# Two of the last values' projections placed around the first attention scores of a fused decoder step

## Chip, cores and metric

One Trainium2 chip, all 8 of its cores, each with its own engines (TensorE or PE, VectorE or DVE, ScalarE or ACT, GpSimd or POOL, and SyncE or SP, which here only issues DMAs). Each core runs the same program on its own data. The metric is device time in microseconds of the slowest core. "Before" is the kernel without the change.

## The reference

One layer of a hybrid decoder: a prompt of 2048 positions and eight sample tokens (one for each core) go through the same weights. Cut to what matters here:

```python
h = _rmsnorm(x, lw['norm_pre_mix'])
u = h @ lw['w_in']
xl, gl, q, k, v = jnp.split(u, SPLITS, axis=-1)
...                                # RG-LRU branch from xl, gl
q1, q2, k1, k2 = rope(...)         # 4 heads, two 64-wide halves each
def probs(q, k):
    s = jnp.einsum('bqhd,bkhd->bhqk', q, k) * scale
    return jax.nn.softmax(jnp.where(mask, s, NEG_INF), axis=-1)
w = probs(q1, k1) - lam * probs(q2, k2)
o = jnp.einsum('bhqk,bkhe->bqhe', w, v)
...                                # norms, output projection, SwiGLU, gated input
```

All data is float32.

## The kernel before

**Tiling and stages.** Core c owns 256 prompt positions and one sample token. It projects keys, values and the recurrent input for all 2050 columns up to its own (zeros ahead of them), in five groups of 410 columns, and queries for its own 258 columns alone. Every matmul is done as three (`products`, line 163): both operands are kept as a rounded part ("hi", made by a ScalarE copy) and a rest ("lo", made by a VectorE or GpSimd subtraction), and hi·hi, hi·lo and lo·hi are added up in PSUM. A projection job of 410 columns thus is 8 blocks times 3 matmuls, 24 in all.

Three stages follow one another in each engine's program: `project` (line 379), `attend` (line 874) and `feed`. Each engine runs its own list in order. The orders are written out by hand, and semaphores tie the engines together: `job_done` counts projection jobs that TensorE has finished, `evacuated` those that ScalarE has copied out of PSUM, `own_done` and `own_taken` the same for the eight jobs of the core's own columns (four for queries, four for the gate of the recurrence).

**The end of `project`.** In the last group TensorE does the jobs of the recurrent input and the keys, then the eight own jobs (line 861 on), then four values' jobs, one for each head (`projection(LAST, j)`, line 870), into four PSUM banks `acc`. SyncE meanwhile stores the last keys to DRAM (line 492), and once the own jobs are done, which frees the memory, it loads head 0's earlier values (line 495), waits for the keys' store, loads head 0's keys in two halves of 1024 keys (line 499), a weight chunk, and then stores the four last values' blocks as ScalarE copies them (line 503).

ScalarE, from line 633 on, handles for h = 0 to 3 the copy of values' job h (lines 566 and 567: the sample's column, then the whole block). After h = 0 it also copies the tail of head 0's values (line 637). After h = 0 and after h = 1 it makes the hi part of one half of the first keys (line 641). VectorE makes their lo parts, half by half (line 817), as the last two instructions of its `project` list.

**The start of `attend`.** Attention runs in eight units (four heads, two tiles of 128 queries each); the work of a unit u on TensorE is `scores(u, 0)` and `scores(u, 1)` for the two halves of the keys (12 matmuls of 512 columns each, line 1238), transposes of values and weights, and the product with the values. Scores go to `s_ps`, two tensors of 1024 columns (one for each of the two softmaxes), the same two for both halves, so that `scores` waits for `max_done`: VectorE's masking of the half before (line 1120, two instructions of 1024 columns for a half, which also give the maxima). Where a head starts, `scores` also waits for the lo part of its half of the keys. TensorE's list waits for all values' copies (line 1324), then does `scores(0, 0)` and `scores(0, 1)`, and enters the loop over units, whose first entries are `scores(1, 0)`, the turning of the first values, and `scores(1, 1)`.

VectorE starts `attend` with the masks of unit 0. ScalarE starts it with the first exponential (line 1016), the copies of the turned values, the hi part of the second head's keys (line 1012; GpSimd makes the lo part, line 971) and the second exponential. SyncE starts it with the load of head 1's keys and values (lines 940, 946), the stores of the core's own keys and values, and three weight chunks.

The PSUM banks of `project` and `attend` are the same memory: `acc` lies under `s_ps`, `gate_ps` (two banks) under the banks of the transposes, and `norm_ps` under the bank of the values' product.

Of the kernel before, what the change touches and what calls it, by code (L numbers as in the profile page):

```python
# [177 lines left out]
def build(nc, io):  # L178
    with ExitStack() as stack:
# [124 lines left out]
        for b in range(2):  # L304
            if b == 1:
# [34 lines left out]
        k_raw, v_stage = late("k_columns", [P, HEADS, G]), late("v_columns", [P, HEADS, G])  # L340
        room.end = room2.end = late_at
        v_out = [sem(f"v_stored_{n}") for n in range(HEADS)]
        stages = [project(nc, io, sem, S, small, ones, ident, sp8, half_sp, neg_half_sp, half_b, eps, nlam, sub08, k_new, v_new, h_last, h_both,
                conv_both, hs, rope, room, hT, squares, x, k_f, kk, v_f, mask, k_raw, v_stage, q_raw, q_swap, q_cos, gl, qq, q8, idx, loaded, stored, keys_split, v_out, load_kept, split_hi, split_lo, split_lo_pool, lo_ready, blocks,
                w_lo, job_done, own_done, evacuated, own_taken, gl_used, q_new_ready, q_new, k_of_last)]
        mix, banks, attention = attend(nc, io, sem, S, ones, ident, eps, nlam, sub08, k_new, v_new, hs, rope, k_f, kk, v_f, vv, mask, v_out, k_raw, v_stage, conv_both, h_both, load_kept, weights, prob, qq, q8, idx, loaded, stored, keys_split, room2,
                     Space(nc, h_at[0], kept_at), kept_at, load_chunk, split_hi, split_lo, blocks, lo_ready, job_done, evacuated, gl_used, s_pe, mix_ready, max_done, q_new_ready, q_new)
# [31 lines left out]
def project(nc, io, sem, S, small, ones, ident, sp8, half_sp, neg_half_sp, half_b, eps, nlam, sub08, k_new, v_new, h_last, h_both,  # L379
# [20 lines left out]
    with ExitStack() as ctx:  # L400
# [23 lines left out]
        conv_ready, states_ready, k_new_ready = sem("conv_out_ready"), sem("states_out_ready"), sem("sample_kv_ready")  # L424


        starts = [[OWN * j - G * g for j in range(SEQ // OWN) if G * g <= OWN * j < G * g + G] for g in range(GROUPS)]
        starts_before = [sum(len(s) for s in starts[:g]) for g in range(GROUPS)]

        def project_sync(sp):  # L430
# [61 lines left out]
            sp.dma_start(io["kT"][:, :, LAST * G:].rearrange("h p t -> p h t"), k_raw[:]).then_inc(k_out, 16)  # L492
            sp.wait_ge(own_done, N_OWN)
            sp.wait_ge(v_out[0], 16 * LAST)
            sp.dma_start(v_f[0][:, 0:LAST * G], io["vT"][0, :, 0:LAST * G]).then_inc(loaded["values"], 16)
            sp.wait_ge(k_out, 16 * GROUPS)
            for half in range(2):
                k = slice(HALF_KEYS * half, HALF_KEYS * half + HALF_KEYS)
                sp.dma_start(k_f[:, k], io["kT"][0, :, k]).then_inc(keys_in[half], 16)
            load_kept(sp, C_OUT)  # L500
            for h in range(HEADS):
                sp.wait_ge(evacuated, k_of_last + h + 1)
                sp.dma_start(io["vT"][h, :, LAST * G:], v_stage[:, h]).then_inc(v_out[h], 16)
            sp.wait_ge(ident_in, 16)

        def project_gpsimd(pool):
# [22 lines left out]
        def project_scalar(act):  # L529
# [21 lines left out]
            def evacuate(g, j):  # L551
                n = N_KEPT * g + j
                act.wait_ge(job_done, n + 1)
                bank = acc[n % 4][:, 0:G]
                if j < LC:
                    wait_if_any(act, xc_ready, LC * (g - 1) + j + 1)
                    A.activation(xpad[:, j, TAPS - 1:], bank, ACT.Copy).then_inc(evacuated, 1)  # L557
                elif j < LC + HEADS:
                    if j == LC:
                        wait_if_any(act, k_out, 16 * g)  # L560
                    A.activation(k_raw[:, j - LC], bank, ACT.Copy).then_inc(evacuated, 1)
                else:
                    h = j - LC - HEADS
                    wait_if_any(act, v_out[h], 16 * g)
                    if g == LAST:
                        A.activation(v_new[:, h:h + 1], bank[:, SAMPLE:SAMPLE + 1], ACT.Copy)
                    A.activation(v_stage[:, h], bank, ACT.Copy).then_inc(evacuated, 1)

            def gates(g, c):
# [60 lines left out]
                    A.activation(gl[:, j - HEADS], bank, ACT.Gelu_apprx_tanh).then_inc(own_taken, 1)  # L630
            act.wait_ge(q_rot, 1)
            A.activation(qq[:, 0], q_raw[:], ACT.Copy).then_inc(q_hi, 1)
            for h in range(HEADS):
                evacuate(LAST, LC + HEADS + h)
                if h == 0:
                    act.wait_ge(evacuated, k_of_last + 1)
                    A.activation(v_f[0][:, LAST * G:], v_stage[:, 0, 0:SAMPLE], ACT.Copy).then_inc(loaded["values_tail"], 1)
                if h < 2:
                    act.wait_ge(keys_in[h], 16)
                    k = slice(HALF_KEYS * h, HALF_KEYS * h + HALF_KEYS)  # L640
                    A.activation(kk[:, 0, k], k_f[:, k], ACT.Copy).then_inc(keys_split[0], 1)

        def project_vector(dve):
            V = nc.vector
# [174 lines left out]
        def project_tensor(pe):  # L819
# [41 lines left out]
            for j in range(N_OWN):  # L861
# [3 lines left out]
                else:  # L865
                    pe.wait_ge(own_taken, j - 3)
                products(nc, acc[j % 4][:, 0:NOWN], KD, blocks(N_KEPT + j), lambda k, part: hT[LAST % 2][:, part, k, OWN_AT:]).then_inc(own_done, 1)
            for j in range(LC + HEADS, N_KEPT):
                pe.wait_ge(own_taken, N_OWN - 3 + j - LC - HEADS)
                projection(LAST, j)  # L870
    return project_sync, project_gpsimd, project_scalar, project_vector, project_tensor


def attend(nc, io, sem, S, ones, ident, eps, nlam, sub08, k_new, v_new, hs, rope, k_f, kk, v_f, vv, mask, v_out, k_raw, v_stage, conv_both, h_both, load_kept, weights, prob, qq, q8, idx, loaded, stored, keys_split, room, own_room, mix_at,
           load_chunk, split_hi, split_lo, blocks, lo_ready, job_done, evacuated, gl_used, s_pe, mix_ready, max_done, q_new_ready, q_new):


    mix = nc.alloc_sbuf_tensor_at("mixed", [P, KD, 2, NOWN], F32R, offset=mix_at)
# [23 lines left out]
    with ExitStack() as ctx:  # L902
# [34 lines left out]
        def attend_sync(sp):  # L937
# [8 lines left out]
                sp.dma_start(v_f[h % 2][:], io["vT"][h, :, 0:SEQ]).then_inc(v_in, 16)  # L946

            load_k(1)
            load_v(1)
            sp.dma_start(io["k_own"], k_raw[:, :, OWN_AT:]).then_inc(stored["k"], 16)  # L950
            for n in range(C_OUT + 1, IN_PLACE):
# [52 lines left out]
        def attend_scalar(act):  # L1004
# [58 lines left out]
            for s in range(UNITS):  # L1063
                h = s // TILES + 1
                if s % TILES == 1 and h < HEADS:
                    keys_hi(h, 1)
                exponentials(s, 0)
                for v in values_at(2 * s):
                    values_taken(*v)
                if s >= 2:  # L1070
# [155 lines left out]
        def attend_tensor(pe):  # L1226
# [35 lines left out]
            def values(u, part):  # L1262
                pe.wait_ge(w_taken, 4 * u + part + 1)
                pe.wait_ge(v_taken, 4 * (u // TILES) + part + 1)
                if part == 0:
                    wait_if_any(pe, o_ready, u)
                for j in range(4):
                    t = 4 * part + j
                    ins = T.matmul(o_ps, wT[:, part, j * P:j * P + P], vv[:, t], start=t == 0, stop=t == KEYS - 1)  # L1269
                ins.then_inc(pv_done, 1)  # L1270
# [50 lines left out]
                    ins = T.transpose(s_ps[pair][:, n * P:n * P + P], o[:, UNITS // 2 * pair + n], ident[:])  # L1321
                ins.then_inc(heads_turned, 1)

            pe.wait_ge(evacuated, N_KEPT * GROUPS)
            scores(0, 0)
            scores(0, 1)
            for s in range(UNITS):
                if s + 1 < UNITS:
                    scores(s + 1, 0)
# [497 lines left out]
```

## Time and profile before

| what | us |
|---|---|
| median of three runs | 749.66 (749.38 to 749.75) |
| the profiled execution's own time | 747.6 |
| its span on the slowest core (core 1), first to last instruction | 745.8 |
| spans of the eight cores in it | 739.3 to 745.8 |

The rows are of one profiled execution; times in them are microseconds from the start of the span, on core 1 unless another core is named. L168 is line 168 of the kernel. A row of a timeline is: start, duration, engine, line, operation, output<-input with shapes, count of instructions merged in the row, and in brackets how long the engine sat idle before it and what ended that. SPq is SyncE's queue of DMA issues. Outputs named `acc` are projections, `scores_ps` the attention scores, `keys_split` the hi or lo part of the keys, `chunk_maxima` what the masking leaves.

### The profile page before, as it was taken

What the parts mean: (1) busy time and instruction counts of PE and PEld (TensorE: products, weight loads), DVE (VectorE), ACT (ScalarE), POOL (GpSimd) and SP (SyncE); (2) the same over time, 40 slices, a digit from 0 to 9 for tenths busy, and PEclk for the clock granted to TensorE, in tenths of its full rate; (3) what the DMA queues carried; (4) which work ended last, traced back from release to release, by engine and by line L of the source; (5) the groups of instructions that cost most, each with busy time, mean ns of one, the idle gap of its engine ahead of it and who ended that gap; (6) DMA issues with size and microseconds to landing.
All of it is one profiled execution on the core that took longest, in us unless ns stands there. A gap on an engine that the chain in (4) does not pass through costs nothing.

```text
span 745.8 us, 11231 instructions; the slowest of 8 cores (739.3 to 745.8 us)
## 1 busy us (share of the span) xinstructions
PE 684.5 (92%) x4482; PEld 636.5 (85%) x4482; DVE 500.4 (67%) x745; ACT 419.8 (56%) x637; POOL 92.9 (12%) x50
## 2 busy tenths in 40 slices
PE   3999899999999999979688899969999999999993
PEld 0879798998998998979467789959999999999893
DVE  3879973955865774682489783467777677644764
ACT  5598359439529618723477786445444544544462
POOL 0025303003003000001168300003000000000110
PEclk8899999999999999999699899998999999999998
DMA  8900380283271157335884021242555555665421
GB/s 228 332 10 1 46 130 40 46 120 134 46 96 75 34 62 176 91 53 164 200 239 167 1 85 58 61 152 85 170 172 196 176 192 174 211 209 177 135 85 58
DMA packets 31428, 91.15 MB, mean 122 GB/s; under 512 B 4688, under 2 KB 12112, under 8 KB 30480
## 3 DMA queue, kind: packets, MB, share of 16 engines
q1 hardware_dynamic: 30736, 88.33, 43.5%
q0 software_dynamic: 640, 2.10, 0.8%
q8 instruction: 36, 0.59, 0.3%
q14 instruction: 16, 0.13, 0.1%
HBM read 78.71 MB, written 10.53 MB: 120 GB/s over the span
## 4 chain that ended last, share of the span: by engine, by line
PE 66%; DVE 18%; ACT 8%; DMA 4%; issue 3%; POOL 1%; SPq 1%; POOLq 0%; ACTq 0%; DVEq 0%
PE acc L168 27%; PE scores_ps L168 18%; PE turned L168 10%; PE scores_ps L1238 3%; PE out_ps L1269 3%; DMA x<-x 3%; DVE scores L1120 2%; DVE weights L289 2%; PE turned L1248 2%; PE gates L833 2%; DVE x L652 2%; ACT weights L283 1%; DVE normed L658 1%; DVE softmax_difference L1140 1%; DVE states L696 1%
## 5 line engine op out<-in xcount | busy, mean ns | idle before, releaser
L168 PEld LDWEIGHTS acc<-normed,weights_kept 128*128 128x128 f32 x1056 | 191.2, 191 | 20.1 <-issue 5.6
L168 PE MATMUL acc<-normed,weights_kept 128*128 128x410 f32 (+1 forms) x1056 | 200.5, 349 | 7.5 <-DVE weights_kept L289 4.2
L289 DVE TENSOR_TENSOR weights<-weights_raw,weights 128x1024 fp32r<-128x1024 f32 x80 | 100.4, 1257 | 74.8 <-ACT weights L283 74.5
L168 PE MATMUL acc<-normed,weights 128*128 128x410 f32 (+1 forms) x576 | 106.8, 345 | 6.9 <-DVE normed L658 6.6
L168 PEld LDWEIGHTS acc<-normed,weights 128*128 128x128 f32 x576 | 103.3, 193 | 11.2 <-issue 7.2
L283 ACT ACTIVATE weights<-weights_raw 128x1024 fp32r<-128x1024 f32 x80 | 84.0, 1051 | 34.1 <-PE scores_ps L168 15.3
L168 PE MATMUL scores_ps<-normed_own,weights 128*128 128x258 f32 x768 | 93.7, 282 | 0.0
L168 PEld LDWEIGHTS scores_ps<-normed_own,weights 128*128 128x128 f32 x768 | 92.6, 189 | 0.1
L168 PE MATMUL turned<-normed_own,weights 128*128 128x258 f32 x480 | 63.1, 291 | 4.9 <-DVE normed_own L1605 3.5
L168 PEld LDWEIGHTS turned<-normed_own,weights 128*128 128x128 f32 x480 | 61.0, 197 | 7.0 <-issue 3.2
L1120 DVE CUSTOM_DVE_ANT_0 scores<-scores_ps,mask 128x1024 f32<-128x1024 f32 x32 | 37.9, 1222 | 25.1 <-PE scores_ps L1238 24.2
L168 PE MATMUL scores_ps<-feed_forward,weights 128*128 128x258 f32 x396 | 48.0, 283 | 0.7 <-DVE feed_forward L1618 0.7
L168 PEld LDWEIGHTS scores_ps<-feed_forward,weights 128*128 128x128 f32 x396 | 47.6, 189 | 0.9 <-DVE feed_forward L1618 0.9
L512 POOL TENSOR_TENSOR squares<-squares 128x1640 f32<-128x1640 f32 (+1 forms) x8 | 23.5, 2938 | 187.7 <-ACT squares L538 187.4
L1516 ACT ACTIVATE feed_forward_f<-gate_normed 128x258 f32<-128x258 f32 x22 | 9.3, 421 | 65.0 <-DVE gate_normed L1629 65.0
L1238 PE MATMUL scores_ps<-keys_split,queries 64*128 64x512 f32 x192 | 32.0, 473 | 11.3 <-DVE chunk_maxima L1120 9.1
L665 DVE SCALAR_TENSOR_TENSOR convolved<-xl_behind_its_past,small_constants,convolved 128x410 f32<-128x410 f32 x60 | 38.8, 646 | 2.1
L557 ACT ACTIVATE xl_behind_its_past<-acc 128x410 f32<-128x410 f32 x20 | 10.3, 513 | 52.1 <-PE acc L168 52.0
L1016 ACT ACTIVATE scores<-scores,minus_maximum 128x2048 f32<-128x2048 f32 x16 | 32.0, 2001 | 11.7 <-DVE minus_maximum L1128 11.7
L1269 PEld LDWEIGHTS out_ps<-values,weights_T 128*128 128x128 f32 x256 | 33.5, 211 | 3.6 <-issue 3.1
L1238 PEld LDWEIGHTS scores_ps<-keys_split,queries 64*128 64x128 f32 x192 | 20.5, 218 | 18.6 <-DVE chunk_maxima L1120 7.6
L652 DVE SCALAR_TENSOR_TENSOR x<-x,small_constants,rstd 128x410 f32<-128x410 f32 x40 | 25.0, 692 | 16.8 <-ACT rstd L544 16.6
(244 smaller groups left out, 947.1 us busy)
## 6 DMA issues: line engine op xcount, KB each, us to landing
weights_raw<-weights SPq DMA_DIRECT2D x80, 512.0 KB, 3.7
weights_kept_raw<-weights SPq DMA_DIRECT2D x24, 512.0 KB, 12.7
x<-x SPq DMA_DIRECT2D x20, 410.0 KB, 13.5
scratch_vT<-v_columns SPq DMA_DIRECT2D x20, 205.0 KB, 6.0
scratch_kT<-k_columns SPq DMA_DIRECT2D x5, 820.0 KB, 12.8
keys<-scratch_kT SPq DMA_DIRECT2D x3, 1024.0 KB, 7.2
values_T<-scratch_vT SPq DMA_DIRECT2D x3, 1024.0 KB, 12.1
rope_tables<-rope SPq DMA_DIRECT2D x5, 410.0 KB, 13.7
```

The lines of the kernel that those rows point to most:

```text
L168: ins = nc.tensor.matmul(out, lhs(k, a), rhs(k, b), start=first and k == 0 and i == 0, stop=last and k == n - 1 and i == 2)
L283: nc.scalar.activation(kept_slot(n)[:, 0], raw[n % RAWS][:], ACT.Copy).then_inc(w_hi, 1)
L289: nc.vector.tensor_tensor(w[:, 1], whole, w[:, 0].bitcast(F32), ALU.subtract).then_inc(w_lo, 1)
L512: nc.gpsimd.tensor_tensor(a[:, 0:half], a[:, 0:half], a[:, half:2 * half], ALU.add).then_inc(halved, 1)
L652: ins = V.scalar_tensor_tensor(x[g % 2][:, k], x[g % 2][:, k], gain[:, k:k + 1], rstd[:], ALU.mult, ALU.mult)
L665: link(V.scalar_tensor_tensor(y, xpad[:, c, j:j + G], conv_w[:, c, j:j + 1], y, ALU.mult, ALU.add))
L833: ins = T.matmul(gate_ps[h][:, 0:G], gate_w[rows, c], xc[rows, (LC * g + c) % XC], start=True, stop=True)
L1016: A.activation(prob[u % 2][:, c], prob[u % 2][:, c], ACT.Exp, bias=nm[:, u % 2, c:c + 1], scale=QSCALE, accum_out=ls[:, u % 2, c:c + 1]).t ...
L1120: V.tensor_tensor_reduce(out=prob[u % 2][:, c, k], in0=s_ps[c][:], in1=mask[:, km], scale=1.0, scalar=-BIG, op0=ALU.add, op1=ALU.max, accu ...
L1238: ins = T.matmul(s_ps[c][:, 512 * n:512 * n + 512], qq[rows, a, h, t * P:t * P + P], kk[rows, b, half * 1024 + 512 * n:half * 1024 + 512 * ...
L1248: ins = T.transpose(wt_ps[n % 2][:, j * P:j * P + P], src[:, (4 * key[2] + j) * P:(4 * key[2] + j + 1) * P], ident[:])
L1269: ins = T.matmul(o_ps, wT[:, part, j * P:j * P + P], vv[:, t], start=t == 0, stop=t == KEYS - 1)
```

## The change

The four last values' jobs become three helpers that are written in `project` and handed to `attend`, and are called one by one from the engines' lists. Job 0 stays ahead of the first scores; job 1 stands between the two halves of unit 0's scores; jobs 2 and 3 follow the second half. They go into four different banks (`acc[0]`, the two gates' banks and the norm's), so that only job 0's lies under a scores' tensor. On ScalarE the copies of jobs 0 to 2 stay in `project`, each ahead of the copy of the keys' half as before, and the copy of the values' tail moves behind the first keys' half; the copy of job 3 moves behind the first exponential. On SyncE the first half of the keys is loaded after the store of the fourth group and without waiting for that of the last one; the second half still waits for it; the values of head 0 come after both; and the store of the last head's values moves behind the load of head 1's keys. The long signatures, through which the helpers are handed over, are left out:

```diff
+        value_banks = [acc[0], gate_ps[0], gate_ps[1], norm_ps]
+        def last_values(pe, h):
+            w = blocks(LC + HEADS + h)
+            if h == 0:
+                pe.wait_ge(own_taken, HEADS + 1)
+            elif h == 1:
+                pe.wait_ge(gates_used, LC * GROUPS)
+                pe.wait_ge(std_ready, GROUPS)
+            products(nc, value_banks[h][:, 0:G], KD, w, lambda k, part: hT[LAST % 2][:, part, k]).then_inc(job_done, 1)
+        def last_values_taken(act, h):
+            act.wait_ge(job_done, N_KEPT * LAST + LC + HEADS + h + 1)
+            wait_if_any(act, v_out[h], 16 * LAST)
+            nc.scalar.activation(v_new[:, h:h + 1], value_banks[h][:, SAMPLE:SAMPLE + 1], ACT.Copy)
+            nc.scalar.activation(v_stage[:, h], value_banks[h][:, 0:G], ACT.Copy).then_inc(evacuated, 1)
+        def store_last_values(sp, h):
+            sp.wait_ge(evacuated, k_of_last + h + 1)
+            sp.dma_start(io["vT"][h, :, LAST * G:], v_stage[:, h]).then_inc(v_out[h], 16)
...
@@ project_sync
             sp.wait_ge(own_done, N_OWN)
             sp.wait_ge(v_out[0], 16 * LAST)
-            sp.dma_start(v_f[0][:, 0:LAST * G], io["vT"][0, :, 0:LAST * G]).then_inc(loaded["values"], 16)
-            sp.wait_ge(k_out, 16 * GROUPS)
+            sp.wait_ge(k_out, 16 * LAST)
             for half in range(2):
                 k = slice(HALF_KEYS * half, HALF_KEYS * half + HALF_KEYS)
+                if half:
+                    sp.wait_ge(k_out, 16 * GROUPS)
                 sp.dma_start(k_f[:, k], io["kT"][0, :, k]).then_inc(keys_in[half], 16)
+            sp.dma_start(v_f[0][:, 0:LAST * G], io["vT"][0, :, 0:LAST * G]).then_inc(loaded["values"], 16)
             load_kept(sp, C_OUT)
-            for h in range(HEADS):
-                sp.wait_ge(evacuated, k_of_last + h + 1)
-                sp.dma_start(io["vT"][h, :, LAST * G:], v_stage[:, h]).then_inc(v_out[h], 16)
+            for h in range(HEADS - 1):
+                store_last_values(sp, h)
...
@@ project_scalar
-            for h in range(HEADS):
-                evacuate(LAST, LC + HEADS + h)
-                if h == 0:
-                    act.wait_ge(evacuated, k_of_last + 1)
-                    A.activation(v_f[0][:, LAST * G:], v_stage[:, 0, 0:SAMPLE], ACT.Copy).then_inc(loaded["values_tail"], 1)
+            for h in range(HEADS - 1):
+                last_values_taken(act, h)
                 if h < 2:
                     act.wait_ge(keys_in[h], 16)
                     k = slice(HALF_KEYS * h, HALF_KEYS * h + HALF_KEYS)
                     A.activation(kk[:, 0, k], k_f[:, k], ACT.Copy).then_inc(keys_split[0], 1)
+                if h == 0:
+                    act.wait_ge(evacuated, k_of_last + 1)
+                    A.activation(v_f[0][:, LAST * G:], v_stage[:, 0, 0:SAMPLE], ACT.Copy).then_inc(loaded["values_tail"], 1)
...
@@ project_tensor
-            for j in range(LC + HEADS, N_KEPT):
-                pe.wait_ge(own_taken, N_OWN - 3 + j - LC - HEADS)
-                projection(LAST, j)
+            last_values(pe, 0)
...
@@ attend_sync
             load_k(1)
+            store_last_values(sp, HEADS - 1)
             load_v(1)
...
@@ attend_scalar
                 exponentials(s, 0)
+                if s == 0:
+                    last_values_taken(act, HEADS - 1)
                 for v in values_at(2 * s):
                     values_taken(*v)
...
@@ attend_tensor
             def values(u, part):
                 pe.wait_ge(w_taken, 4 * u + part + 1)
                 pe.wait_ge(v_taken, 4 * (u // TILES) + part + 1)
+                if part == 0 and u == 0:
+                    pe.wait_ge(evacuated, N_KEPT * GROUPS)
...
-            pe.wait_ge(evacuated, N_KEPT * GROUPS)
+            pe.wait_ge(own_taken, 2 * HEADS)
+            pe.wait_ge(evacuated, k_of_last + 1)
             scores(0, 0)
+            last_values(pe, 1)
             scores(0, 1)
+            last_values(pe, 2)
+            last_values(pe, 3)
+            pe.wait_ge(evacuated, k_of_last + 3)
             for s in range(UNITS):
```

## Rows read from the trace of the kernel before

**Rows 1.** The chain that ended last, its shares of the span by engine.

```profile
PE 66%; DVE 18%; ACT 8%; DMA 4%; issue 3%; POOL 1%; SPq 1%; POOLq 0%; ACTq 0%; DVEq 0%
```

**Rows 2.** Timeline of TensorE on core 1, own projections to unit 1's scores.

```profile
320.25 6.05 PE L168 MATMUL acc<-normed,weights_kept 128*128 128x258 f32 x48 [2.09 <-DVE weights_kept L289]
328.42 25.57 PE L168 MATMUL acc<-normed,weights_kept 128*128 128x258 f32 x144 [2.11 <-DVE weights_kept L289]
354.65 1.64 PE L1238 MATMUL scores_ps<-keys_split,queries 64*128 64x512 f32 x12 [0.67 <-ACT v_columns L567]
358.96 2.54 PE L1238 MATMUL scores_ps<-keys_split,queries 64*128 64x512 f32 x12 [2.67 <-DVE chunk_maxima L1120]
363.89 2.93 PE L1238 MATMUL scores_ps<-keys_split,queries 64*128 64x512 f32 x12 [2.40 <-DVE chunk_maxima L1120]
...
369.29 2.93 PE L1238 MATMUL scores_ps<-keys_split,queries 64*128 64x512 f32 x12 [0.57 <-DVE chunk_maxima L1120]
```

**Rows 3.** Timeline of ScalarE on core 1, values' and keys' copies to unit 2.

```profile
340.50 0.17 ACT L566 ACTIVATE sample_v<-acc 128x1 f32<-128x1 f32 x1 [3.16 <-PE acc L168]
...
343.49 1.06 ACT L641 ACTIVATE keys_split<-keys 128x1024 fp32r<-128x1024 f32 x1 [1.84 <-DMA keys<-scratch_kT]
345.01 0.17 ACT L566 ACTIVATE sample_v<-acc 128x1 f32<-128x1 f32 x1 [0.46 <-PE acc L168]
...
354.62 1.28 ACT L1016 ACT_TABLE_LOAD   x1
364.26 2.00 ACT L1016 ACTIVATE scores<-scores,minus_maximum 128x2048 f32<-128x2048 f32 x1 [8.37 <-DVE minus_maximum L1128]
...
369.24 1.05 ACT L1012 ACTIVATE keys_split<-keys 128x1024 fp32r<-128x1024 f32 x1
...
390.41 1.06 ACT L1012 ACTIVATE keys_split<-keys 128x1024 fp32r<-128x1024 f32 x1
```

**Rows 4.** Timeline of VectorE on core 1, second keys' subtraction and first masks.

```profile
346.56 1.23 DVE L817 TENSOR_TENSOR keys_split<-keys,keys_split 128x1024 fp32r<-128x1024 f32 x1 [0.75 <-ACT keys_split L641]
356.44 1.23 DVE L1120 CUSTOM_DVE_ANT_0 scores<-scores_ps,mask 128x1024 f32<-128x1024 f32 x1 [8.64 <-PE scores_ps L1238]
...
357.58 1.22 DVE L1120 CUSTOM_DVE_ANT_0 scores<-scores_ps,mask 128x1024 f32<-128x1024 f32 x1
```

**Rows 5.** Timeline of SyncE's DMA issues on core 1.

```profile
335.99 0.33 SPq L495 DMA_DIRECT2D values_T<-scratch_vT  x1
336.82 0.79 SPq L499 DMA_DIRECT2D keys<-scratch_kT  x2
...
355.04 0.38 SPq L940 DMA_DIRECT2D keys<-scratch_kT  x1
...
379.22 0.33 SPq L940 DMA_DIRECT2D keys<-scratch_kT  x1
```

**Rows 6.** DMA issues, 290 to 400 us: count, KB each, median us to landing.

```profile
keys<-scratch_kT SPq DMA_DIRECT2D x3, 1024.0 KB, 7.2
...
values_T<-scratch_vT SPq DMA_DIRECT2D x1, 820.0 KB, 5.6
```

**Rows 7.** Stretches on core 1: busy us by engine, then PEclk, DMA share, GB/s.

```profile
364.00:367.00 3.00, 3.00 (x13) 1.96 (x14) 0.34 (x3) 2.10 (x2) 0.00 (x0) 0.50 0.94 186
...
377.00:379.30 2.30, 0.81 (x8) 0.57 (x7) 2.30 (x5) 2.30 (x4) 2.20 (x1) 1.00 0.24 13
```

**Rows 8.** Timeline of TensorE on core 0, own products and unit 0, 1 scores.

```profile
320.41 7.54 PE L168 MATMUL acc<-normed,weights_kept 128*128 128x258 f32 x48 [2.09 <-DVE weights_kept L289]
...
357.62 1.64 PE L1238 MATMUL scores_ps<-keys_split,queries 64*128 64x512 f32 x12 [2.67 <-DVE chunk_maxima L1120]
361.72 2.12 PE L1238 MATMUL scores_ps<-keys_split,queries 64*128 64x512 f32 x12 [2.46 <-DVE chunk_maxima L1120]
```

More of the change, by code:

```diff
@@ L342, in build @@
         v_out = [sem(f"v_stored_{n}") for n in range(HEADS)]
-        stages = [project(nc, io, sem, S, small, ones, ident, sp8, half_sp, neg_half_sp, half_b, eps, nlam, sub08, k_new, v_new, h_last, h_both,
+        projection, last = project(nc, io, sem, S, small, ones, ident, sp8, half_sp, neg_half_sp, half_b, eps, nlam, sub08, k_new, v_new, h_last, h_both,
                 conv_both, hs, rope, room, hT, squares, x, k_f, kk, v_f, mask, k_raw, v_stage, q_raw, q_swap, q_cos, gl, qq, q8, idx, loaded, stored, keys_split, v_out, load_kept, split_hi, split_lo, split_lo_pool, lo_ready, blocks,
-                w_lo, job_done, own_done, evacuated, own_taken, gl_used, q_new_ready, q_new, k_of_last)]
+                w_lo, job_done, own_done, evacuated, own_taken, gl_used, q_new_ready, q_new, k_of_last)
+        stages = [projection]
         mix, banks, attention = attend(nc, io, sem, S, ones, ident, eps, nlam, sub08, k_new, v_new, hs, rope, k_f, kk, v_f, vv, mask, v_out, k_raw, v_stage, conv_both, h_both, load_kept, weights, prob, qq, q8, idx, loaded, stored, keys_split, room2,
-                     Space(nc, h_at[0], kept_at), kept_at, load_chunk, split_hi, split_lo, blocks, lo_ready, job_done, evacuated, gl_used, s_pe, mix_ready, max_done, q_new_ready, q_new)
+                     Space(nc, h_at[0], kept_at), kept_at, load_chunk, split_hi, split_lo, blocks, lo_ready, job_done, evacuated, gl_used, s_pe, mix_ready, max_done, q_new_ready, q_new, last, own_taken, k_of_last)
         stages.append(attention)
@@ L564, in evacuate @@
                     wait_if_any(act, v_out[h], 16 * g)
-                    if g == LAST:
-                        A.activation(v_new[:, h:h + 1], bank[:, SAMPLE:SAMPLE + 1], ACT.Copy)
                     A.activation(v_stage[:, h], bank, ACT.Copy).then_inc(evacuated, 1)
@@ L867, in project_tensor @@
                 products(nc, acc[j % 4][:, 0:NOWN], KD, blocks(N_KEPT + j), lambda k, part: hT[LAST % 2][:, part, k, OWN_AT:]).then_inc(own_done, 1)
-            for j in range(LC + HEADS, N_KEPT):
-                pe.wait_ge(own_taken, N_OWN - 3 + j - LC - HEADS)
-                projection(LAST, j)
-    return project_sync, project_gpsimd, project_scalar, project_vector, project_tensor
+            last_values(pe, 0)
+    return (project_sync, project_gpsimd, project_scalar, project_vector, project_tensor), (last_values, last_values_taken, store_last_values)
 def attend(nc, io, sem, S, ones, ident, eps, nlam, sub08, k_new, v_new, hs, rope, k_f, kk, v_f, vv, mask, v_out, k_raw, v_stage, conv_both, h_both, load_kept, weights, prob, qq, q8, idx, loaded, stored, keys_split, room, own_room, mix_at,
-           load_chunk, split_hi, split_lo, blocks, lo_ready, job_done, evacuated, gl_used, s_pe, mix_ready, max_done, q_new_ready, q_new):
+           load_chunk, split_hi, split_lo, blocks, lo_ready, job_done, evacuated, gl_used, s_pe, mix_ready, max_done, q_new_ready, q_new, last, own_taken, k_of_last):
+    last_values, last_values_taken, store_last_values = last
     mix = nc.alloc_sbuf_tensor_at("mixed", [P, KD, 2, NOWN], F32R, offset=mix_at)
```

## The prediction

> **What bounds the kernel now.** I read the chain that ended last first, for which engine it runs through; then TensorE's timeline from the own projections to the third group of scores, on the slowest core; then ScalarE's, VectorE's and SyncE's timelines of the same stretch, for what is issued in which order; last the DMA landings, the clock by stretch, and another core. TensorE carries 66% of the chain and VectorE 18% [rows 1], so a wait put into TensorE's order here moves the end. The reader should see three waits in TensorE's rows: 0.67 us before the first scores (for ScalarE's copy of the last values), 2.67 us before the second half and 2.40 us before the next unit's first half, both for VectorE's masking [rows 2]. The change wants to lay the last values' jobs over such waits. It should also be seen that the keys' copies and splits (ScalarE 343.49, VectorE's second at 346.56) are over some 7 us before the first scores at 354.65 [rows 2 to 4]: today they run beside the values' jobs and cost nothing.
>
> **The change part by part.** The work of TensorE is the same: four values' jobs of 24 products, three groups of scores, only in another order. A job takes 4.51 us (the copies of two jobs start at 340.50 and 345.01) [rows 3], a group of scores 1.64 us at full clock [rows 2]. So the sum is made of waits, old and new, and of the clock.
>
> *Waits removed.* The 0.67, the 2.67 and the 2.40 [rows 2]: the fourth job's bank is no scores' bank, so nothing waits for its copy before the scores of unit 1; the masks of the second half lie beside the third and fourth jobs (9.0 us against some 2.5). Together 5.74 us off.
>
> *New wait 1, before the first half's scores.* They wait for the split of the first keys, which now has one job to hide behind. When job 0 ends, ScalarE first copies its values, then the first keys; VectorE subtracts; then the scores can start. The same chain stands in today's trace for job 1 and the second keys: from the values' copy at 345.01 to the end of VectorE's subtraction, 346.56 + 1.23 = 347.79, is 2.78 us [rows 3, 4]. With some 0.15 for the hand-over at either end: 2.95 us.
>
> *New wait 2, before the second half's scores.* On ScalarE the copy of the second keys stands behind the copy of job 1's values, and job 1 stands behind the first scores on TensorE. So the second keys, though they landed long before, begin only when job 1 ends: again 2.78 us to the split. On VectorE both subtractions stand ahead of the first mask, in program order, so the masks of the first half can't start earlier either; and the second scores write into the banks that these masks read. From the first mask's start to the second scores is 358.96 − 356.44 = 2.52 us today [rows 2, 4]. Wait 2 is 2.78 + 2.52 + 0.05 = 5.35 us. The job between the halves hides nothing: what it was to cover starts when it ends.
>
> Waits together: 2.95 + 5.35 − 5.74 = **+2.56 us**.
>
> *Loads.* The first keys are issued when the own projections end (335.99) instead of 336.82, and ahead of the values [rows 5]. They are needed when ScalarE has copied job 0's values, some 5.1 us after that issue. The 820 KB of values landed 5.6 us after the same issue [rows 6]; these 512 KB are less, so the wait grows by 0 to 0.5 us; I take 0, as less should land before more. Behind 820 KB, as today, they came at 343.49, 6.7 us after their issue [rows 3, 5]: the far bound, 1.6 us. The second keys and the values are needed many us later: 0.
>
> *The last store on SyncE.* The fourth values' store moves behind the second head's keys, whose load now goes out when the third values are copied instead of at 355.04 [rows 5]. It takes 7.2 us to land [rows 6]; ScalarE turns to these keys 2.42 us after unit 1's first scores end (369.24 against 363.89 + 2.93) [rows 2, 3]. From the third copy to there lie about a job less 0.7, a group of scores and that 2.42, 7.9 us: hidden by 0.7. Behind the fourth store are queued the second head's values, the own keys and values and three weight chunks; they go out 11.2 us later against the scores (1.0 us before unit 1's first scores end, instead of 366.82 − 354.6 = 12.2). The DMA engines were 94% busy with them at 364 to 367 and quiet again (24%) by 377 [rows 7], 2.2 us before the third head's keys are issued (379.22), which ScalarE needs at 390.41: 11.2 us, so 4.0 of slack [rows 3, 5, 6]. The block's end moves by 11.2 us at most, and by 4.0 if all the 7.2 of the second head's keys, now ahead of it, come off. Less the quiet 2.2 and the slack, ScalarE stalls between 0 and 5.0 us there. I take 0, since that load shared the engines with the block before; the rest is a rival.
>
> *The fourth values' copy on ScalarE* stands behind the first exponential. That (2.00) and its table load (1.28) [rows 3] lie between the third copy and the fourth job's end, 3.3 of 3.9 us: 0. Behind it are queued the turned values, the second head's keys and the second exponential; if it came late all would.
>
> *The clock.* On core 1 the scores took 2.54, 2.93 and 2.93 us instead of 1.64 [rows 2], as the grant stood at 0.50 (1.2 GHz) [rows 7]: 3.48 us lost. It fell after the wait of 2.67, and rose only after several dense us. On core 0 the same groups took 1.64 and 2.12: 0.5 lost [rows 8]. By such rows, three on each core, the eight cores lost 0.5 to 3.5, in the mean 1.7. What a wait costs when a dense run follows stands earlier: after one of 2.09 us core 0 needed 7.54 us for the 48 own products that took core 1 6.05 [rows 2, 8]: 1.5 us. The new waits (2.95 and 5.35) are both longer than that one, and dense jobs follow. I charge 1.5 each, 3.0 us; the bounds are 0 and about 3.5 (what core 1 lost in the series of waits). The Trainium skill, "TensorE: Matmul & The Clock Gate", in "HAM oscillation — how this bites in real kernels", speaks against this change: idle stretches between bursts put the engine back to its half clock and each burst begins slow. By that rule both waits are charged, as here; without it only +2.56 less the old loss would stand.
>
> *Sum.* On core 1: 2.56 + 3.0 − 3.48 = +2.1 us, so the profiled execution's own time, 747.6, would become 749.7. It lies 2.06 under the median of the runs, 749.66. With the mean loss of the cores: 2.56 + 3.0 − 1.7 = +3.9. The slowest core decides, and it is likelier one that lost much; I take **+3.0** between them, 749.66 + 3.0 = **752.7 us**. Nothing behind gives it back: later work waits for TensorE and VectorE in their order, so the shift goes through to the end.
>
> **Rivals.**
> 1. *The clock pays for the waits: no change.* If TensorE keeps 2.4 GHz from job 0 to unit 2's scores, core 1 has 2.56 − 3.48 = −0.9: 748.7 us. It decides where the new loss falls under 3.48 − 2.56 = 0.9 us. For it: the waits now stand between dense jobs, not between short scores, and the first wait of 2.09 us left core 1 at full clock. Against it: 5.35 us is twice any wait of this stretch. With one slow stretch of 1.5 it is +0.6, 750.2. Both together 0.17.
> 2. *The stores collide.* If the third head's keys come late by the half of those 5.0 us, 2.5 more: 755.2. For it: a busy block moves towards that load and the gathers of the sample's pages. Against it: SyncE is free to issue the block at once. 0.17.
> 3. *The change does what it seems made for.* Were the second keys copied while job 1 runs, wait 2 would be gone: 752.7 − 5.35 = 747.3. ScalarE's order in the code excludes it, unless the profile's end of job 1 lies later than the engine's own. 0.05.
> 4. *The early load does nothing for the time*: the scores wait for ScalarE's order, not for the DMA. This is part of the forecast; if the half lands at its far bound, 1.6 more, 754.3.
>
> **How the numbers follow.** The forecast with rival 4 has 0.61, at 751.2 to 754.6. The range reaches down to rival 1 with one slow stretch, 749.5, and up past rival 2 and the higher clock loss, 756.5; left out are rival 3, rival 1 at its full size and the collision at its worst, about 0.18 in all. A measurement of this kernel tells some 0.2%, 1.5 us, from no change. Slower by more: 0.61 nearly whole and rival 2, 0.75. Within: most of rival 1, 0.17. Faster by more: rival 3 and what rival 1 has under 748.2, 0.08.
>
> **What would show it.** Right: the first scores wait some 3 us for VectorE's split of the keys, with ScalarE's keys' copy directly behind its copy of job 0; the second scores wait some 5.3 us for a mask's maxima; no wait ahead of unit 1's first scores; the granted clock at 0.50 for part of job 1 and of the third job. Wrong: a second wait under 3 us; scores waiting for a DMA; ScalarE waiting for keys at unit 2; a clock of 1.00 from the first wait to unit 1. The forecast falls if unit 1's first scores end less than 32 us after the own projections do on the slowest core: it is 30.9 now (366.82 − 335.99), 31.3 by the waits at full clock, and 34.3 with the 3.0.

## The result, and the profile after

| | us |
|---|---|
| changed kernel, median of four runs | 764.46 (760.12 to 768.28) |
| kernel before, beside it | 749.52 |
| ratio | 1.020, 95% interval 1.0156 to 1.0244 |
| the profiled execution of the changed kernel | 760.12; span of its slowest core (core 7) 758.3 |

The change costs about 15 us, in the direction of the forecast (752.7) and far beyond its range (up to 756.5). Ratios and intervals, here and below, are of executions in the faster of the kernel's two states alone, and so differ a little from the quotients of the medians. The rows below are of the changed kernel, core 7. The lines have moved: scores are L1263, masks L1145, the first keys' copies L660 and splits L839, the later heads' L1035 and L994, the values' copies L443 and L444. Jobs 1 and 2 appear as `gates`, job 3 as `norm_sums`, after the banks.

Timeline of TensorE:

```profile
342.52 2.93 PE L1263 MATMUL scores_ps<-keys_split,queries 64*128 64x512 f32 x12 [3.02 <-DVE keys_split L839]
345.38 6.12 PE L168 MATMUL gates<-normed,weights_kept 128*128 128x410 f32 x24
356.75 2.93 PE L1263 MATMUL scores_ps<-keys_split,queries 64*128 64x512 f32 x12 [5.24 <-DVE chunk_maxima L1145]
359.60 5.86 PE L168 MATMUL gates<-normed,weights_kept 128*128 128x410 f32 x24
365.30 4.68 PE L168 MATMUL norm_sums<-normed,weights_kept 128*128 128x410 f32 x24
369.91 1.67 PE L1263 MATMUL scores_ps<-keys_split,queries 64*128 64x512 f32 x12
...
378.26 1.70 PE L1263 MATMUL scores_ps<-keys_split,queries 64*128 64x512 f32 x12 [1.10 <-DVE chunk_maxima L1145]
...
407.56 2.93 PE L1263 MATMUL scores_ps<-keys_split,queries 64*128 64x512 f32 x12 [10.28 <-POOL keys_split L994]
```

This is to be read against [rows 2]. The two new waits stand where they were expected, 3.02 and 5.24 us, and unit 1's first scores (369.91) wait for nothing. The last row was not expected: 10.28 us ahead of the first scores of unit 4, for GpSimd's split of the third head's keys. Timelines of ScalarE and then of VectorE, against [rows 3, 4]:

```profile
339.54 0.17 ACT L443 ACTIVATE sample_v<-acc 128x1 f32<-128x1 f32 x1 [3.17 <-PE acc L168]
339.61 0.51 ACT L444 ACTIVATE v_columns<-acc 128x410 f32<-128x410 f32 x1
340.06 1.06 ACT L660 ACTIVATE keys_split<-keys 128x1024 fp32r<-128x1024 f32 x1
...
351.54 0.17 ACT L443 ACTIVATE sample_v<-gates 128x1 f32<-128x1 f32 x1 [9.99 <-PE gates L168]
351.61 0.51 ACT L444 ACTIVATE v_columns<-gates 128x410 f32<-128x410 f32 x1
352.00 1.06 ACT L660 ACTIVATE keys_split<-keys 128x1024 fp32r<-128x1024 f32 x1
...
404.01 1.06 ACT L1035 ACTIVATE keys_split<-keys 128x1024 fp32r<-128x1024 f32 x1 [11.51 <-DMA keys<-scratch_kT]
```

```profile
353.09 1.23 DVE L839 TENSOR_TENSOR keys_split<-keys,keys_split 128x1024 fp32r<-128x1024 f32 x1 [10.71 <-ACT keys_split L660]
354.23 1.22 DVE L1145 CUSTOM_DVE_ANT_0 scores<-scores_ps,mask 128x1024 f32<-128x1024 f32 x1
```

The second keys' copy stands behind job 1's values (352.00 behind 351.61), the mask behind the split (354.23 behind 353.09): wait 2 is that chain. At 404.01 ScalarE has waited 11.51 us for a DMA. SyncE's issues, against [rows 5]:

```profile
366.52 0.38 SPq L962 DMA_DIRECT2D keys<-scratch_kT  x1
370.62 0.32 SPq L448 DMA_DIRECT2D scratch_vT<-v_columns  x1
370.98 0.43 SPq L968 DMA_DIRECT2D values_T<-scratch_vT  x1
371.45 0.66 SPq L973 DMA_DIRECT2D k_own<-k_columns  x1
372.16 2.30 SPq L267 DMA_DIRECT2D weights_kept_raw<-weights  x3
374.50 3.06 SPq L977 DMA_DIRECT2D v_own<-v_columns  x4
...
382.51 0.33 SPq L962 DMA_DIRECT2D keys<-scratch_kT  x1
```

The third head's keys go out at 382.51, right behind the block that waited for the fourth values' copy. DMA issues from 382 to 410 us (count, KB each, median us to landing), and stretches (busy us by engine, PEclk, DMA share, GB/s):

```profile
keys<-scratch_kT SPq DMA_DIRECT2D x1, 1024.0 KB, 21.5
values_T<-scratch_vT SPq DMA_DIRECT2D x1, 1024.0 KB, 23.6
pages_k<-cache_k,page_rows POOLq DMA_INDIRECT x4, 9.6
```

```profile
356.70:359.60 2.90, 2.85 (x12) 1.97 (x12) 0.00 (x0) 0.00 (x0) 0.00 (x0) 0.50 0.00 0
...
382.00:386.00 4.00, 3.18 (x26) 2.84 (x27) 3.43 (x6) 2.96 (x5) 3.30 (x4) 1.00 1.06 147
...
398.00:402.00 4.00, 0.00 (x0) 0.00 (x0) 0.00 (x0) 0.00 (x0) 0.00 (x0) 0.70 0.99 282
```

The keys took 21.5 us to land, against 7.2 in [rows 6], with the DMA engines full from their issue on, and from 398 to 402 us no engine computes at all. The block's first load and its last store, as issues and to landing, on core 1 of the kernel before and on core 7 of the changed one (the issue of its first load, 370.98, is shown above):

```profile
355.46 0.46 SPq L946 DMA_DIRECT2D values_T<-scratch_vT  x1
...
364.77 0.62 SPq L956 DMA_DIRECT2D h_out<-states_out  x1
h_out<-states_out SPq DMA_DIRECT2D x1, 4.0 KB, 15.9
```

```profile
378.29 0.57 SPq L979 DMA_DIRECT2D h_out<-states_out  x1
h_out<-states_out SPq DMA_DIRECT2D x1, 4.0 KB, 22.7
```

So the block's last store landed 1.5 us after the third head's keys went out before (364.77 + 15.9 against 379.22), and 18.5 us after it now (378.29 + 22.7 against 382.51).

**The balance.** Two rows of the kernel before, unit 2's and unit 4's first scores on its core 1 (TensorE's timeline):

```profile
374.77 1.66 PE L1238 MATMUL scores_ps<-keys_split,queries 64*128 64x512 f32 x12 [0.65 <-DVE chunk_maxima L1120]
...
394.53 1.66 PE L1238 MATMUL scores_ps<-keys_split,queries 64*128 64x512 f32 x12
```

From the end of the own projections (335.99 before, 335.03 after) to unit 2's first scores it is 43.2 instead of 38.8 us, 4.4 more; from there to unit 4's 29.3 instead of 19.8, 9.5 more. With the 1.0 us by which core 7's own projections end earlier that is 13.0 at unit 4, and 12.5 in the spans (758.3 against 745.8). So on these cores a third of the loss lies ahead of unit 2, where the forecast put all of it, and two thirds lie between unit 2 and unit 4, where the third head's keys come late.

### The profile page after: what moved, and what is told of

Same layout as the page of the kernel before. It is cut to its first block, busy times and chain, and to the rows that moved or that the text cites. A ratio compares the mean times of both kernels' runs of the same rounds, so it can differ in the third digit from the quotient of the medians.

```text
span 758.3 us, 11233 instructions; the slowest of 8 cores (751.2 to 758.3 us)
## 1 busy us (share of the span) xinstructions
PE 687.4 (91%) x4482; PEld 639.1 (84%) x4482; DVE 500.3 (66%) x745; ACT 419.5 (55%) x637; POOL 92.5 (12%) x50
## 4 chain that ended last, share of the span: by engine, by line
PE 68%; DVE 13%; ACT 8%; DMA 6%; issue 2%; POOL 2%; POOLq 0%; SPq 0%; ACTq 0%; DVEq 0%
PE acc L168 29%; PE scores_ps L168 17%; PE turned L168 9%; DMA keys<-scratch_kT 4%; PE out_ps L1296 2%; PE scores_ps L1263 2%; PE gates L855 2%; DVE weights L289 2%; PE gates L168 2%; DVE scores L1145 2%; PE turned L1273 1%; ACT weights L283 1%; DVE x L674 1%; DMA x<-x 1%; DVE softmax_difference L1165 1%
## 5 line engine op out<-in xcount | busy, mean ns | idle before, releaser
L168 PEld LDWEIGHTS acc<-normed,weights_kept 128*128 128x128 f32 x984 | 179.2, 192 | 17.4 <-issue 5.6
L168 PE MATMUL acc<-normed,weights_kept 128*128 128x410 f32 (+1 forms) x984 | 188.2, 350 | 5.1 <-DVE weights_kept L289 2.7
L1263 PE MATMUL scores_ps<-keys_split,queries 64*128 64x512 f32 x192 | 30.5, 454 | 25.0 <-DVE chunk_maxima L1145 11.7
L1145 DVE CUSTOM_DVE_ANT_0 scores<-scores_ps,mask 128x1024 f32<-128x1024 f32 x32 | 37.9, 1222 | 20.2 <-PE scores_ps L1263 19.3
L1263 PEld LDWEIGHTS scores_ps<-keys_split,queries 64*128 64x128 f32 x192 | 19.9, 210 | 31.3 <-POOL keys_split L994 12.1
L687 DVE SCALAR_TENSOR_TENSOR convolved<-xl_behind_its_past,small_constants,convolved 128x410 f32<-128x410 f32 x60 | 38.8, 646 | 2.1
L1296 PE MATMUL out_ps<-values,weights_T 128*128 128x128 f32 x256 | 34.5, 290 | 0.2 <-ACT weights_T L1046 0.2
## 6 DMA issues: line engine op xcount, KB each, us to landing
weights_kept_raw<-weights SPq DMA_DIRECT2D x24, 512.0 KB, 12.5
```

The costliest lines, as they stand in the source:

```text
L168: ins = nc.tensor.matmul(out, lhs(k, a), rhs(k, b), start=first and k == 0 and i == 0, stop=last and k == n - 1 and i == 2)
L687: link(V.scalar_tensor_tensor(y, xpad[:, c, j:j + G], conv_w[:, c, j:j + 1], y, ALU.mult, ALU.add))
L1145: V.tensor_tensor_reduce(out=prob[u % 2][:, c, k], in0=s_ps[c][:], in1=mask[:, km], scale=1.0, scalar=-BIG, op0=ALU.add, op1=ALU.max, accu ...
L1263: ins = T.matmul(s_ps[c][:, 512 * n:512 * n + 512], qq[rows, a, h, t * P:t * P + P], kk[rows, b, half * 1024 + 512 * n:half * 1024 + 512 * ...
```

## The experiments

Eleven kernels. Ratios are to the kernel before, run on the same chip beside them (749.9 us in the first group, 748.4 in the second, 750.5 in the third). "Wait for keys" is ScalarE's for the third head's keys, over the eight cores; in the changed kernel it is 5.5 to 12.0 us.

| kernel | median us | ratio, 95% interval | wait for keys, us |
|---|---|---|---|
| early_block | 753.42 | 1.0055 (1.0028 to 1.0083) | none |
| keys_first | 756.75 | 1.0089 (1.0059 to 1.0119) | 5.3 to 13.3 |
| both | 750.94 | 1.001 (0.998 to 1.004) | 0.4 to 4.8 on seven cores |
| late_block | 756.30 | 1.0086 (1.0059 to 1.0113) | 1.4 to 11.9 |
| load_alone | 748.56 | 0.9993 (0.9974 to 1.0013) | none |
| pages_late | 764.47 | 1.0207 (1.0171 to 1.0242) | 4.0 to 8.4 |
| defer_alone | 754.78 | 1.0074 (1.0046 to 1.0101) | none |
| both_defer | 746.97 | 0.9965 (0.994 to 0.999) | none |
| two_ahead | 744.06 | 0.9895 (0.9857 to 0.9934) | none |
| before_defer | 749.49 | 1.000 (0.9976 to 1.0024) | none |
| small_late | 764.34 | 1.0174 (1.0129 to 1.0219) | 5.6 to 13.3 |

Theory A: the transfers queued behind the last values' stores collide with the third head's keys. Theory B: the two waits and the clock ahead of unit 1. Rivals C: the gathers of the sample's pages do it; D: the wait for keys only shows what was lost earlier.

**early_block**, the changed kernel with SyncE's order altered:

```diff
-            for h in range(HEADS - 1):
+            for h in range(2):
                 store_last_values(sp, h)
...
             load_k(1)
-            store_last_values(sp, HEADS - 1)
-            load_v(1)
             sp.dma_start(io["k_own"], ...)
             for n in range(C_OUT + 1, IN_PLACE):
                 load_kept(sp, n)
+            store_last_values(sp, 2)
+            load_v(1)
+            store_last_values(sp, 3)
```

> The changed kernel with SyncE's order altered alone: head 1's keys, the own keys' store and the three weight chunks are issued after the second values' store instead of behind the third and fourth. Theory A (transfers queued behind the last values' stores reach into the load of head 2's keys): ScalarE's wait for those keys (11.5 us) and TensorE's before unit 4's second scores... that is, the 10.3 us wait for GpSimd's split, fall under 2 us, and the time falls by 8 to 10, to 754 to 757. Rival C (the gathers of the sample's pages hold the keys up, whatever stands behind the stores): the wait stays at 6 to 10 us and the time at 760 or more. Rival D (the time is lost in the two new waits and the slow clock ahead of unit 1, the wait for keys is only what is left over): the wait goes, but the time falls by less than 3.

The wait is gone on every core, and the median is 11 us under the changed kernel's. Waits 1 and 2 are as they were (2.96 and 5.25 on its core 0). What is left over the kernel before, 0.55%, is theory B's part. The median is 0.6 us under the expected span; D falls; C in its whole form falls too, as the gathers stayed.

**late_block**, the kernel before with one wait added:

```diff
             load_k(1)
+            sp.wait_ge(s_done, 6)
             load_v(1)
```

> The kernel before with one wait added on SyncE: head 1's values and all that is queued behind them are issued only when unit 1's first scores have ended, some 11 us later than before; the order of the values' jobs, of the keys and of all engines' work stays. Theory A: ScalarE waits 4 to 11 us for head 2's keys and the time is 754 to 760. Rival C and rival D: no wait of over 1 us there, 749 to 751.

This alone makes the wait for the third head's keys, and a loss of 6.4 us, without any of the changed order. SyncE's issues, TensorE and ScalarE of its core 4:

```profile
356.26 0.38 SPq L940 DMA_DIRECT2D keys<-scratch_kT  x1
367.45 0.32 SPq L946 DMA_DIRECT2D values_T<-scratch_vT  x1
```

```profile
404.78 2.93 PE L1239 MATMUL scores_ps<-keys_split,queries 64*128 64x512 f32 x12 [10.43 <-POOL keys_split L972]
```

```profile
401.24 1.06 ACT L1013 ACTIVATE keys_split<-keys 128x1024 fp32r<-128x1024 f32 x1 [11.47 <-DMA keys<-scratch_kT]
```

On this core the same two waits as in the changed kernel, 10.43 and 11.47. Two cores waited only 1.4, below the 4 expected. That the later block makes the wait for those keys is thus shown from both sides: early_block takes it away, late_block makes it.

**keys_first**, the changed kernel with ScalarE's order altered:

```diff
                 last_values_taken(act, h)
-                if h < 2:
-                    act.wait_ge(keys_in[h], 16)
-                    k = slice(HALF_KEYS * h, HALF_KEYS * h + HALF_KEYS)
+                for half in range(2 if h == 0 else 0):
+                    act.wait_ge(keys_in[half], 16)
+                    k = slice(HALF_KEYS * half, HALF_KEYS * half + HALF_KEYS)
                     A.activation(kk[:, 0, k], k_f[:, k], ACT.Copy).then_inc(keys_split[0], 1)
```

> The changed kernel with ScalarE's order altered alone: both halves of the first keys are copied directly behind the copy of values' job 0. Theory B (wait 2 comes from ScalarE's order): TensorE's wait before the second half's scores (5.24 us) falls under 0.5 us, the wait before the first scores stays near 3, unit 1's first scores end 5 to 7 us earlier after the own projections than the 36.6 us of the changed kernel. By theory A the wait for head 2's keys stays at some 10 us, so the time is 757 to 760. If the second wait had another cause (masks or banks) it stays at 2.4 or more and the time at 762 or more.

Timeline of TensorE on its core 4:

```profile
342.89 2.93 PE L1263 MATMUL scores_ps<-keys_split,queries 64*128 64x512 f32 x12 [2.96 <-DVE keys_split L839]
345.75 4.96 PE L168 MATMUL gates<-normed,weights_kept 128*128 128x410 f32 x24
350.64 1.66 PE L1263 MATMUL scores_ps<-keys_split,queries 64*128 64x512 f32 x12
...
400.85 2.93 PE L1263 MATMUL scores_ps<-keys_split,queries 64*128 64x512 f32 x12 [12.05 <-POOL keys_split L994]
```

Wait 2 is gone, and with it the second slow stretch: the scores at 350.64 take 1.66. The order of two copies on ScalarE made it. The first wait alone put the first scores to 2.92 us or more on every core. Unit 1's first scores end 28.4 us after the own projections in the mean of the cores, against 35.0 in the changed kernel and 30.0 before. The wait for keys stays, and the time is at the expected lower end.

**both**, the two alterations together.

> The two alterations together. If A and B are separate and add up: 764.5 - 9 - 6 = 749.5, with waits of 3 us before the first scores and none of over 2 us at head 2's keys; as waits of 5.7 us are gone against 3 new, 745 to 750. If they share a cause, no more than the larger alone: 754 or more.

750.94: together they gain some 14 us on the changed kernel, less than the 11.0 and 7.7 that they gain alone, and the time is just above the expected 745 to 750: no better than the kernel before. Seven cores still wait up to 4.8 us for the third head's keys. On core 0 these go out 22.2 us behind the second head's keys, where it was 27.5 in early_block, with the same transfers between them.

**defer_alone**, the changed kernel with the stores of the own outputs moved (1 MB in rows of 1032 bytes, and 16 KB in rows of under 128); **small_late** moves the 16 KB alone:

```diff
-            sp.dma_start(io["k_own"], ...)          # and v_own, conv_out, h_out
...
+            load_k(2)
+            load_v(2)
+            sp.dma_start(io["k_own"], ...)          # and v_own, conv_out, h_out
+            load_k(3)
+            load_v(3)
```

> The changed kernel with the stores of the own keys and values and of the two small outputs moved behind the loads of head 2's keys and values; the values of head 1 and the weight chunks stay late. Theory A says that the bytes in front count: about a third of them are gone, so the wait of ScalarE for head 2's keys falls from 11.5 to 3 to 7 us and the time to 756 to 760. If it is the weights and the values alone the wait stays at 9 or more; if it is the small rows of these stores alone the wait goes, and the time falls to 753 to 755.

> The changed kernel with the two small outputs alone (12 and 4 KB, rows of under 128 bytes) moved behind the loads of head 2's keys and values; the own keys and values, 1 MB in rows of 1032 bytes, stay in front. If the 1 MB counts: ScalarE's wait for head 2's keys stays at 6 us or more on most cores, and the time at 761 or more. If the tiny rows count: the wait falls under 3 us and the time to 753 to 757.

Without these stores in front the wait is gone altogether, where 3 to 7 us were to be left if their share of the bytes counted; the values and the weights stayed late and did no harm by themselves. With the 16 KB alone moved nothing changes, so it is the 1 MB of own keys and values that does it here. But early_block leaves half of that MB (the own values) and the second head's values late, and has no wait either. So getting either part of the block out of the way is enough, and no single transfer is shown to be the cause. Whether the bytes of these stores, their short rows or that they are writes makes them dear was not separated.

**pages_late**, the changed kernel with the eight gathers behind GpSimd's split of the third head's keys.

> The changed kernel with GpSimd's eight gathers of the sample's pages moved behind its split of head 2's keys. Theory A in its narrow form (only what is queued ahead on SyncE's own queue counts): head 2's keys still land 19 us or more after their issue and ScalarE waits 8 us or more. Rival C in part (the gathers share the engines with that queue and make the wait long): landing in 12 to 17 us, ScalarE's wait 3 to 7 us. Rival C whole: the wait gone. The time is no measure here, since the gathers' own users come later.

In between. On its core 7 the keys went out at 384.82 and ScalarE got them after a wait of 5.87:

```profile
401.96 1.06 ACT L1035 ACTIVATE keys_split<-keys 128x1024 fp32r<-128x1024 f32 x1 [5.87 <-DMA keys<-scratch_kT]
```

From the keys' issue to ScalarE's copy it is 17.1 us here instead of 21.5, and in the mean of the cores 17.2 instead of 21.0 (on core 0 it hardly moves, 18.5 and 18.7). The mean wait is 6.6 instead of 9.3. The gathers take their part, under a third; most of the wait is there without them. The Trainium skill, "DMA: Bandwidth & Descriptors", in "Issuing engines are not separate DMA queues", says that transfers issued by different engines run on the same sixteen DMA engines and interleave. The shorter landing without the gathers agrees with it.

**load_alone**, the kernel before with the early load alone (the change's hunk for the keys and values, without the stores').

> The kernel before with the early load alone: the first half of the keys goes out without waiting for the last keys' store, the values behind both halves; jobs, copies and stores stay. By the prediction's step (the keys are split long before the scores) it is worth nothing: the same time as before within 0.2%, with ScalarE's first copy of the keys 1 to 3 us earlier. If the order of these loads had a part in the lost time, 1 us or more slower.

No change, and ScalarE's first copy of the keys is free to start as soon as the values' tail is done (340.53 on its core 1). In the old order of the jobs, where the split keys have some 7 us to spare, the part is inert; no run takes it out of the changed kernel.

**both_defer**, `both` with the own stores moved as in defer_alone, and **before_defer**, the kernel before with that move alone.

> SyncE's early order, both keys' copies behind values' job 0, and the stores of the own keys and values and the small outputs behind the loads of head 2's keys and values. In the run with the first two alone ScalarE still waited 0.4 to 4.8 us for head 2's keys on most cores. If that is all that kept it from beating the kernel before, these waits go and the time is 744 to 748. If the clock or another wait has taken the place, 749 or more.

> The kernel before with the stores of the own keys and values and of the two small outputs moved behind the loads of head 2's keys and values, all else as it was. It has no wait for head 2's keys to lose, so theory A says no change within 0.3%, and what the best versions gain is from the order of the jobs. If it gains 2 us or more, their gain is from the stores.

both_defer is 0.35% under the kernel before, before_defer equals it. So the stores' move gains nothing by itself. With `both` at 1.001, the jobs' order shows a gain only when these stores are out of the way.

**two_ahead**, both_defer with job 1 ahead of the first scores:

```diff
             last_values(pe, 0)
+            last_values(pe, 1)
...
             scores(0, 0)
-            last_values(pe, 1)
+            last_values(pe, 2)
             scores(0, 1)
-            last_values(pe, 2)
             last_values(pe, 3)
```

> The version of the last run (SyncE's early order, both keys' copies behind values' job 0, own stores behind head 2's keys) with job 1 moved ahead of the first scores, job 2 between the halves and job 3 behind the second. If the waits are what the theory says, none is left: the keys' split of 2.8 us lies beside job 1, the masks of 2.4 beside jobs 2 and 3; TensorE goes from the own projections to unit 1's first scores in 4 x 4.5 + 3 x 1.65 = 23 us without a wait of over 0.5, against 28.8 and more before. The time is 5 to 8 us under the kernel before: 741 to 744. Rival: the clock or the DMAs take it back, 746 or more, with a wait of over 2 us named behind unit 1.

Timeline of TensorE on its core 3:

```profile
341.98 4.67 PE L168 MATMUL gates<-normed,weights_kept 128*128 128x410 f32 x24
346.58 1.66 PE L1266 MATMUL scores_ps<-keys_split,queries 64*128 64x512 f32 x12
348.17 4.77 PE L168 MATMUL gates<-normed,weights_kept 128*128 128x410 f32 x24
352.87 1.66 PE L1266 MATMUL scores_ps<-keys_split,queries 64*128 64x512 f32 x12
354.46 4.77 PE L168 MATMUL norm_sums<-normed,weights_kept 128*128 128x410 f32 x24
359.15 1.66 PE L1266 MATMUL scores_ps<-keys_split,queries 64*128 64x512 f32 x12
```

No wait and full clock in all of it: 23.1 us from the own projections to the end of unit 1's first scores, on every one of the eight cores, against 29.2 to 30.8 in the kernel before. The ratio is 1.05% under the kernel before, and 744.06 us is at the expected upper end, 744. It is the best of the orders that were run.

## Why the prediction was right and wrong

**Right: the waits.** Wait 1 was 2.95 in the forecast and 3.02 here (2.96 to 3.67 over the cores), wait 2 5.35 and 5.24, and unit 1's first scores wait for nothing. keys_first shows that wait 2 is ScalarE's order.

**Right in kind, too small in size: the clock.** The second scores took 2.93 us on all eight cores, at a grant of 0.50 on core 7, and jobs 1 and 2 lost 1.4 and 1.2 us on core 7 (6.12 and 5.86 against job 3's 4.68). From the own projections to the end of unit 1's first scores it was 35.0 us in the mean, 33.3 to 36.7 over the cores. Less the 31.3 of the waits at full clock that is 3.7 lost in the mean, where 3.0 were charged; core 7 lost some 5.2 (36.55 less 31.3), beyond the bound of 3.5. Rival 1 did not come. The Trainium skill, "TensorE: Matmul & The Clock Gate", in "HAM oscillation — how this bites in real kernels", says that bursts after idle stretches begin slow. The 2.93 us on all eight cores agree with that.

**Right as far as shown: the loads and the fourth copy.** The first keys were taken to cost nothing, with 0.5 us as the near bound and 1.6 as the far one; two cores waited for them, 0.60 and 0.30 us (cores 0 and 2). That the early load is worth nothing is shown for the old order alone (load_alone). In the changed kernel ScalarE starts on these keys 5.0 us after the own projections (340.06 on core 7), and in the kernel before they came only after 7.5 [rows 3, 5], so there the early load may well be worth something; no run shows how much. The fourth values' copy hid. Wrong here by a little: the second head's keys, forecast to be hidden by 0.7 us, made ScalarE wait 0.2 to 1.7 us on four cores.

**Wrong: "The last store on SyncE".** The step saw the right transfer, the third head's keys, and the right place, ScalarE's copy of them, and priced it from 0 to 5.0 us, taking 0, "since that load shared the engines with the block before"; rival 2 had 2.5 at a chance of 0.17. Measured: 5.5 to 12.0 us of ScalarE's time. The reason for the 0 hardly fits the step's own row, by which the engines were at 24% in the 2.3 us ahead of that load. The upper bound failed too. It moved the block's end by at most 11.2 us, and let the keys take their usual 7.2 us from then on. Against the keys' issue the block's end moved by 17.0 us (1.5 us behind it on core 1 before, 18.5 on core 7 now): 12.2 because it went out later (its first load 11.5 us ahead of the keys instead of 23.8), and 4.8 because it took longer. The keys landed 3.0 us behind it, 21.5 after their issue. The gathers, which now are issued within the block's time (382 to 393 us) and were left out of the sum, have a part in that (pages_late); why the rest of it was slow (147 GB/s with the engines full, at 382 to 386) stays open. Most of the loss, and all of the miss, are this term: without it (early_block, defer_alone) the kernel has 753.4 and 754.8, inside the range.

## What to carry to other kernels

A DMA issue moved behind a later event on a queue takes all that is queued behind it along; add up what is then in flight when the next transfer that someone waits for goes out, with the other queues' transfers, and bound its landing by that sum and not by the block's shift alone. Work put between two steps to cover a wait covers it only if what the second step waits for does not itself wait for that work, on any engine's list. And stores that nobody waits for are better put behind a load that somebody waits for, where both go out close together (defer_alone); with the stores out early enough it made no difference (before_defer).

## What the runs showed of the hardware

With 1 MB of stores in rows of 1032 bytes and 2.5 MB of loads issued shortly ahead of it, and gathers beside it, a load of 1 MB landed in 21.5 us, where it took 7.2 in the kernel before; with the stores behind it no one waited for it (defer_alone). In the changed kernel a wait of 5.25 us of TensorE was followed by scores of 2.93 us instead of 1.66 on all eight cores, and a wait of 2.96 to 3.67 us by scores of 2.69 us or more on five of them; in keys_first a wait of 2.96 to 3.90 us was followed by 2.92 us or more on all eight.
